# Expert gate stores of block 3: issued by ScalarE on its hardware queue instead of by GpSimd

### What is the reference?

```python
def block(args):
    x_blk, i_blk, g_blk = args
    act = jnp.einsum('td,ted->te', x_blk, u[i_blk]).astype(f32)
    hid = jax.nn.gelu(act, approximate=False) * g_blk
    return jnp.einsum('te,ted->td', hid.astype(v.dtype), v[i_blk])
```

### What was edited?

The two calls of `store_gates` move from GpSimd's loop to ScalarE's, at the same chunks (48 and 59), behind ScalarE's work of that chunk. Source, target, sizes and semaphores stay as they are.

```diff
@@ GpSimd
-            def store_gates(tiles, first):
-                pool.wait_ge(g_out, 4 + 2 * tiles)
-                by_pair = g_st[:, 0, :, 0:40].rearrange("p (n j) t -> p j n t", j=2)
-                for j in range(2):
-                    at = j * GATE_ROW + T_SPREAD + first
-                    pool.dma_start(gate_rows[:, :, at:at + 40].rearrange("n p t -> p n t"), by_pair[:, j, :, :]).then_inc(g_stored, 16)
@@
             for n in range(N_U):
                 store_activations(n)
-                if n == FIRST_TILE_AT + 5:
-                    store_gates(5, 0)
-                if n == FIRST_TILE_AT + len(GATE_TILES):
-                    store_gates(len(GATE_TILES), 40)
@@ ScalarE
+            def store_gates(tiles, first):
+                act.wait_ge(g_out, 4 + 2 * tiles)
+                by_pair = g_st[:, 0, :, 0:40].rearrange("p (n j) t -> p j n t", j=2)
+                for j in range(2):
+                    at = j * GATE_ROW + T_SPREAD + first
+                    act.dma_start(gate_rows[:, :, at:at + 40].rearrange("n p t -> p n t"), by_pair[:, j, :, :]).then_inc(g_stored, 16)
@@
                 if 0 <= n - FIRST_TILE_AT < len(GATE_TILES):
                     gates_out(n - FIRST_TILE_AT)
+                if n == FIRST_TILE_AT + 5:
+                    store_gates(5, 0)
+                if n == FIRST_TILE_AT + len(GATE_TILES):
+                    store_gates(len(GATE_TILES), 40)
                 if n == N_U - 2:
                     act.wait_ge(g_stored, 64)
```

### Where does the old version spend its time?

How to read it: one execution, slowest core, us unless ns; L and a number is a source line. 1 busy time by engine, 2 the same in 40 slices (tenths; PEclk the granted TensorE clock), 3 DMA queues, 4 the chain that set the end, 5 groups by cost and what they waited for, 6 DMA issues and landing times. The chain is left out here.

```text
span 2782.8 us, 38793 instructions
## 1 busy us (share of the span) xinstructions
PE 2631.8 (95%) x14045; PEld 1324.2 (48%) x14045; DVE 1944.2 (70%) x3255; ACT 1232.5 (44%) x1316; POOL 952.1 (34%) x728
## 2 busy tenths in 40 slices
PE   6988999999999998999999899999999799999994
PEld 3464544444444443444444454455544455555552
DVE  4545788888966543888888854356533688888885
ACT  5432322323234332333333443354432588888884
POOL 0000000077777664888888300000000333322221
PEclk9988999999999999999999999999999799999997
DMA  5201576343443558999999632222113599999993
GB/s 197 106 31 46 217 259 228 136 160 138 166 152 138 155 163 265 345 367 363 367 364 365 258 122 92 90 77 76 61 61 136 216 391 397 397 398 393 393 407 144
DMA packets 144092, 614.83 MB, mean 221 GB/s; under 512 B 25568, under 2 KB 41952, under 8 KB 94304
## 3 DMA queue, kind: packets, MB, share of 16 engines
q1 hardware_dynamic: 57312, 411.62, 39.1%
q0 software_dynamic: 49056, 132.36, 13.6%
q10 hardware_dynamic: 37600, 69.22, 7.1%
HBM read 539.59 MB, written 73.53 MB: 220 GB/s over the span
## 5 line engine op out<-in xcount | busy, mean ns | idle before, releaser
L745 PE MATMUL ps<-a_hi,w_hi 128*128 128x512 bf16 (+2 forms) x1760 | 649.1, 371 | 13.9 <-issue 6.5
L746 PE MATMUL ps<-a_lo,w_hi 128*128 128x512 bf16 (+2 forms) x1760 | 649.0, 371 | 0.0
L747 PE MATMUL ps<-a_hi,w_lo 128*128 128x512 bf16 (+2 forms) x1760 | 648.8, 371 | 0.0
L745 PE MATMUL ps<-w_hi,arena 128*128 128x512 bf16 (+1 forms) x1600 | 610.1, 381 | 23.7 <-ACT arena L1660 14.6
L746 PE MATMUL ps<-w_lo,arena 128*128 128x512 bf16 (+1 forms) x1600 | 609.5, 381 | 0.0
L747 PE MATMUL ps<-w_hi,arena 128*128 128x512 bf16 (+1 forms) x1600 | 609.4, 381 | 0.0
L1970 DVE TENSOR_TENSOR w_lo<-w_st,w_hi 128x2048 bf16<-128x2048 f32 x127 | 290.5, 2289 | 226.4 <-ACT w_hi L1454 140.5
L1454 ACT ACTIVATE w_hi<-w_st 128x2048 bf16<-128x2048 f32 x127 | 242.4, 1908 | 319.6 <-PE ps L747 305.2
L627 POOL DMA_INDIRECT gate_dram<-arena x256 | 313.9, 1226 | 85.3 <-issue 79.3
L1460 ACT ACTIVATE xn<-ps 128x512 f32<-128x512 f32 x128 | 76.2, 597 | 468.7 <-PE ps L747 320.9
L745 PEld LDWEIGHTS ps<-a_hi,w_hi 128*128 128x128 bf16 x1760 | 173.0, 98 | 202.0 <-issue 18.2
(11 more groups left out here) (402 smaller groups left out, 3843.5 us busy)
## 6 DMA issues: line engine op xcount, KB each, us to landing
w_st<-in_w_all SPq DMA_DIRECT2D x260, 1024.0 KB
arena<-in_w_all SPq DMA_DIRECT2D x64, 1024.0 KB
act_dram<-xn POOLq DMA_DIRECT2D x64, 512.0 KB
xn<-in_w_all SPq DMA_DIRECT2D x32, 1024.0 KB, 9.3
arena<-act_dram ACTq DMA_DIRECT2D x64, 384.0 KB
gate_dram<-xn ACTq DMA_DIRECT2D x14, 1536.0 KB, 8.5
arena<-gate_dram ACTq DMA_DIRECT2D x64, 336.0 KB
a_hi<-in_w_all SPq DMA_DIRECT2D x16, 1024.0 KB, 9.0
```

The source lines that it names most:

```text
L745: pe.matmul(dst, l_hi, r_hi, start=start, stop=False)
L746: pe.matmul(dst, l_hi, r_lo, start=False, stop=False)
L747: return pe.matmul(dst, l_lo, r_hi, start=False, stop=stop)
```

### How fast was the old version?

| | |
|---|---|
| median of 3 runs | 2785.22 us (2778.17 to 2785.83) |
| profiled execution: time / span | 2784.4 us / 2782.8 us |
| TensorE busy | 95% of the span |
| VectorE / ScalarE / GpSimd busy | 70% / 44% / 34% |
| GpSimd's queue (q0) | 13.6% of 16 engines' span |
| ScalarE's queue (q10) | 7.1% |
| SyncE's queue (q1) | 39.1% |

### What was predicted before the run?

The prediction took TensorE to bound the chunks around the change. From 2785 us it took 10 us for the waits removed, added 26 us for ScalarE's holds, and rounded down a little to 2799 us, range 2771 to 2816.

### What happened to the run time?

About level: a run takes 0.30% less time than it did.

| | before | after |
|---|---|---|
| median | 2785.52 us (20 runs, 2777.64 to 2790.22) | 2775.02 us (20 runs, 2771.85 to 2783.09) |
| ratio | | 0.9970, 95% interval 0.9963 to 0.9977 |
| span of the profiled execution | 2782.8 us | 2777.6 us |
| issue of the two gate stores of a pair | GpSimd, pauses of 13.88 and 12.52 us | ScalarE, holds of 9.02 and 8.51 us |
| second gelu of chunk 48 to that of chunk 63 | 179.05 us | 168.16 us |

The kernel is faster by 0.3%, some 8 us by the ratio. The last row is taken from the starts of ScalarE's gelus, 898.87 to 1077.92 us before and 901.41 to 1069.57 us after.

The account below looks back on a forecast made before the run.

Parts of the forecast that it names:

- What bounds, and what the change takes away: Chunks around the change: TensorE bounds, idle 4.93 and 4.82 us behind the gate-store pairs; both waits go, about -10 us.
- The forecast of -10 us: Behind the two pairs of gate stores: gelu's waits for GpSimd's store of activations go, and TensorE's idle time with them.
- The hold of ScalarE: At each pair: ScalarE stands still for one pause, about 13 us, and most of the second store, about 10 us more.
- the forecast's mechanism: At each pair: ScalarE's queue holds less than GpSimd's, so issuing keeps ScalarE standing while stores drain, 23 us per pair.
- The price of the hold: Behind each pair: TensorE has two tiles, 10 us, in hand, then idles about 13 us; 26 us in all.
- slower as the likeliest outcome: Whole kernel: slower by over 0.3%, chance 0.49, against 0.31 for faster by over 0.3% and 0.20 for within 0.3%.
- The forecast's fastest case: At the gate stores: ScalarE's queue takes all runs in a microsecond or two, only the two waits go; about 2775 us.
- the case that it had at 2781 us: At each pair: queue holds one store, not two; ScalarE stands 13 us, TensorE loses about 3 us; hardly changed.

### Why was the prediction wrong?

- **What bounds, and what the change takes away: right, but too small.** TensorE did bound the 64 chunks, and it stood idle behind each pair of gate stores because ScalarE's gelu waited 11.30 and 12.76 us for GpSimd's store of activations, which stood behind 16,384 runs of 160 bytes. The forecast of -10 us took the idle time alone, and of the second gap only the 4.82 us that lay in the one stretch of 10 us that it read; the whole gap was 5.57 us. Against a kernel with next to no gates stored, these two places cost the kernel before 14.7 us (6.4 and 8.3). The rest is clock: TensorE came back from the gaps of 4.93 and 5.57 us at half clock, 0.42 us from matmul to matmul instead of 0.22, for about 3 and 5 us, which cost 1.4 and 2.5 us more. The profile of the kernel before showed it: a granted clock of 0.84 and 0.66 in these two stretches.
- **The hold of ScalarE: the step that failed.** The forecast had ScalarE held for one whole store and most of the next, 23 us for a pair. It was held for 9.4 and 8.9 us. The first store's issue took 0.38 us with 8192 runs in it, and the second was held only until 2.7 and 2.5 us before the first landed; nothing holds ScalarE for the second store's own draining, because no third follows. The forecast read from GpSimd's pauses of 13.88 and 12.52 us that no second store is issued while the first drains, and then supposed that ScalarE's queue takes even less. With each store cut into four, so that eight follow one another, the same bytes held ScalarE for 15.8 and 15.2 us, and the kernel took 2789.3 us, slower than before (ratio 1.0018): the forecast's mechanism, with more stores than the change has.
- **The price of the hold: right in kind, far too large in size.** TensorE was to lose 26 us. A hold of 9.4 us is less than two tiles (11.25 us in a chunk with gates, 10.36 without), and even with 1.9 us of the weights' high half ahead of the gelus TensorE waited for them only 0.87 and 1.25 us. A third wait of 1.22 us came by a way that the forecast did not have: the held ScalarE also made the weights' high half late, VectorE waited 11.61 us for it, and TensorE then waited for VectorE's inputs of a gate tile. TensorE's clock did not fall, and the two places cost 3.8 us (2.4 and 1.4) over the kernel with next to no gates. With the holds of 15 us they cost 19.0 us.
- **The sum.** -14.7 us removed, +3.8 us added, +2.0 us given back where GpSimd issues its last store of activations 3.5 us behind the gelu instead of 0.9 us: -8.9 us, against 0.3% (0.9970, 0.9963 to 0.9977), some 8 us, measured. The forecast was -10 and +26 us, 2799 us, with slower as the likeliest outcome; it came out at 2775.0 us. The forecast's fastest case, ScalarE's queue taking all runs in a microsecond or two, named 2775 us, but that it met the measured time is luck: the queue did not take them so. What happened was nearest to the case that it had at 2781 us, one store taken at once and only the other waited for: it had the hold at 13 us and TensorE's loss at 3 us for a pair, measured were 9.4 us and 1.4 to 2.4 us, and the two waits taken away were worth 14.7 us and not 10.

**The main cause of the measured outcome** is that stores of activations no longer stand behind a pair of back-to-back gate stores, which had cost 14.7 us, while ScalarE's hold of 9 us costs only 3.8 us. That it is the clump and not the engine was shown by leaving all stores on GpSimd and only putting the two of a pair one chunk apart: 2769.3 us, ratio 0.9953 (0.9934 to 0.9972), with no wait of a gelu for a store of activations left. The same spacing on ScalarE gave 2772.1 us (0.9963, 0.9948 to 0.9979) with four issues of 0.38 us each. In both, the stretch from the second gelu of chunk 48 to that of chunk 63 took 164.33 us, as it did with next to no gates stored; the kernel before took 179.05 us for it and the kernel after 168.16 us.

The Trainium skill, page "DMA: Bandwidth & Descriptors", section "SWDGE vs HWDGE vs iDMA", says that the software and the hardware queues feed different internal queues of each DMA engine, which serves them in turn. The trace agrees as far as it goes: with the gate stores on ScalarE's queue, stores of activations on GpSimd's landed in 3.5 to 6.9 us between 895 and 945 us, while the gate stores took 12.1 and 25.1 us.

What stays open: how much of the old wait was GpSimd's late issue (17.9 and 10.2 us) and how much the queue behind it (8 and 15 us), since spacing the stores ends both; and why GpSimd's last store of activations is late wherever its program lacks the gate stores. Its idle time there, 12.48 us, is the same to the hundredth in all four kernels measured that have no gate stores in GpSimd's program, and no engine or DMA is named for it; its cause is open. With the spaced stores on GpSimd the last store of activations left on time, and yet the first conversion came 9.37 us behind the last gelu, against 8.13 us with the change and 6.13 us before; so a late issue is not all that costs time there.

### What carries over to other kernels?

Here a long store in short runs was cheap for the engine that issued it (0.38 us on ScalarE, 2.8 us on GpSimd) as long as nothing followed closely on the same queue: the second one, and whatever small transfer stood behind, paid. So space such stores by their draining time (here 8192 runs of 160 bytes landed in 11 to 16 us, and one chunk of 10 to 11 us between them was enough) before moving them to another engine, and don't cut them into pieces that are issued together. Where they must stand together, compare the hold with the work that the bounding engine has in hand: a hold of 9 us against 10 to 11 us of work cost 1.4 and 2.4 us, one of 15.5 us cost 9.5 us. And look at what else the held engine makes: here its late weights reached TensorE over VectorE.

### What did the runs show of the hardware?

- ScalarE's issue of 8192 runs of 160 bytes took 0.38 us, as much as its issues of 1.5 MB with which the table of gates is zeroed (0.378 us). Going by the Trainium skill, page "Perfetto Trace Analysis", section "DMA Instruction — HWDGE (DVE, Sync)", the sequencer is held until all descriptors of its own transfer are generated. No run here shows when the descriptors were ready. The trace shows that the issuing instruction ended 11 us and more before its store landed, and that it was the next issue that was held, for 9.02 and 8.51 us.
- Where issues stood back to back, the next one ended 2.0 to 2.8 us before the store ahead landed (twice 3.4), in sixteen cases with stores of 2048 and of 8192 runs. Issued a chunk later, it took 0.38 us though the store ahead landed only 4.5 us after its start. Eight stores of 2048 runs drained in 20.6 us from the first issue, two of 8192 in 25.5 and 26.7 us.
- TensorE's granted clock fell behind gaps of about 5 us (to half speed for about 3 us after 4.93 us idle and for 5 us after 5.57 us) and did not fall behind gaps of 0.87, 1.22 and 1.25 us.
